# Second layer's first shift and scale: weighting and k-sum moved from TensorE to GpSimd

### What does this kernel compute?

```python
mod_ctx = (jax.nn.silu(c_ctx) @ w_mod[layer] + b_mod[layer])[None, None, :]
mod_lat = (jax.nn.silu(c) @ w_mod[layer] + b_mod[layer])[:, None, :]
sh1, sc1, g1, sh2, sc2, g2 = jnp.split(mod, N_MOD, axis=-1)
h = _rms_norm(x, norm1_w) * (1.0 + sc1) + sh1
...
h2 = _rms_norm(x, norm2_w) * (1.0 + sc2) + sh2
x = x + g2 * _conv_ffn(h2, w_up, conv_w, conv_b, w_down)
```

### What was edited?

GpSimd itself now multiplies each loaded block of weights with the two vectors' values, which stand one per partition, and sums the eight blocks of a vector in SBUF. This makes two accumulators of 128 x 1024, one for each token group. TensorE only sums these over the partitions, with a constant that has ones in one column (`pick`). The blocks are loaded one at a time into one buffer, and each has its multiplication waited for before the next block is loaded. TensorE's pieces move later: the first vector's sum stands after the up-projection of chunk 1, the second's after that of chunk 2; the turns stand after the down-projection of chunk 1 and within that of chunk 2. The program has 60 arithmetic instructions of 128 x 1024 more on GpSimd: 32 multiplications and 28 additions.

```diff
+        pick = sb("pick", [P, 2, 32])
...
+        m_acc = m_next[:, 2:4, :]
...
             def next_half(L, v, h):
                 if L < 1:
-                    pe.wait_ge(next_in, 64 * (2 * v + h + 1))
-                    for k in range(4 * h, 4 * h + 4):
-                        ins = mod_products(mod_ps, m_next[:, k % 4, :], k)
-                    ins.then_inc(next_used, 1)
+                    if h == 0:
+                        pe.wait_ge(next_acc, 30 * v + 30)
+                        for i in range(2):
+                            for j in range(4):
+                                ins = mm(mod_ps[32 * j:32 * j + 32, :], pick[:, i, :], m_acc[:, i, 256 * j:256 * j + 256], i == 0, i == 1)
+                        ins.then_inc(next_used, 1)
                     if h == 1:
                         pe.wait_ge(next_rows, v + 1)
...
-                    if v < 2:
-                        next_half(L, v, 0)
+                    if v > 0:
+                        next_half(L, v - 1, 0)

                     if v < 2:
                         square_units(down, n, lambda k, first=first: pe.wait_ge(g_ok, NJ * L + first + k + 2))
-                        next_half(L, v, 1)
+                        if v == 1:
+                            next_half(L, 0, 1)
...
                         feature_job(L, u, square_cols(t), t, CHUNKS[2], (g_hi, g_lo), arrive)
+                    if u == U_DOWN[2]:
+                        next_half(L, 1, 1)
...
                         square_units(down)
-                        if L < 1:
-                            act.wait_ge(next_used, 2 * v + 2)
+                        if L < 1 and v == 1:
+                            act.wait_ge(next_used, 1)
                             act.activation(mod_rows[:, :], mod_ps, ACT.Copy).then_inc(next_rows, 1)

                 for s in range(2):
                     split(L, U_DOWN[2] + s + 1)
+                    if L < 1 and s == 0:
+                        act.wait_ge(next_used, 2)
+                        act.activation(mod_rows[:, :], mod_ps, ACT.Copy).then_inc(next_rows, 1)
...
                     if name == "n2b":
                         if L < 1:
-                            for n in range(4):
-                                if n == 0:
-                                    pool.wait_ge(h2_ok, 2 * KD)
-                                else:
-                                    pool.wait_ge(next_used, n)
-                                for k in range(4):
-                                    at = 4 * (n % 2) + k
-                                    pool.dma_start(m_next[:, k, :], w_mod_v[1, :, at, D * (n // 2):D * (n // 2) + D]).then_inc(next_in, 16)
+                            pool.wait_ge(h2_ok, 2 * KD)
+                            def next_block(m):
+                                pool.dma_start(m_next[:, 0, :], w_mod_v[1, :, m % KD, D * (m // KD):D * (m // KD) + D]).then_inc(next_in, 16)
+                            count = 0
+                            for m in range(2 * KD):
+                                v, k = m // KD, m % KD
+                                if v and k == 0:
+                                    pool.wait_ge(next_used, v)
+                                next_block(m)
+                                pool.wait_ge(next_in, 16 * m + 16)
+                                for i in range(2):
+                                    by = silu_c[:, k, i:i + 1]
+                                    to = m_acc[:, i, :] if k == 0 else m_next[:, 1 - i, :]
+                                    if k and i == 0:
+                                        pool.wait_ge(next_acc, count)
+                                    pool.tensor_scalar(to, m_next[:, 0, :], by, None, ALU.mult).then_inc(next_acc, 1)
+                                    count += 1
+                                    if k:
+                                        pool.wait_ge(next_acc, count)
+                                        pool.tensor_tensor(m_acc[:, i, :], m_acc[:, i, :], to, ALU.add).then_inc(next_acc, 1)
+                                        count += 1
+                                pool.wait_ge(next_acc, count)
```

More of the change, by code:

```diff
@@ L298, in program @@
         next_in = sem("next_in")
+        next_acc = sem("next_acc")
         next_used = sem("next_used")
@@ L2418, in _, with next_bias @@
                         rest_b(k - 1)
+                def next_bias(v):
+                    dve.wait_ge(next_turned, v + 1)
+                    add_bias(mod_next[:, KD * v:KD * v + KD, :],
+                             prm[:, C_BMOD + 48 + KD * v:C_BMOD + 48 + KD * v + KD]).then_inc(next_ok, 1)
                 first = 0
@@ L2455, in _ @@
                         square_units(down, 40)
[L2456 to L2460, removed]
+                    if v == 1 and L < 1:
+                        next_bias(0)
                 chain.link(dve.memset(sq_acc[:, :], 0.0))
@@ L2471, in _ @@
                 if L < 1:
+                    next_bias(1)
                     dve.wait_ge(next_ok, 2)
@@ L2561, in _ @@
             pool.memset(half[:, :], -0.5).then_inc(pool_chain, 1)
-            pool.wait_ge(pool_chain, 1)
+            pool.memset(pick[:, :, :], 0.0).then_inc(pool_chain, 1)
+            pool.wait_ge(pool_chain, 2)
+            for i in range(2):
+                ins = pool.memset(pick[:, i, i:i + 1], 1.0)
+            ins.then_inc(pool_chain, 1)
+            pool.wait_ge(pool_chain, 3)
             flat = lambda a, r: a.rearrange("(r n) -> r n", n=P) if r == 1 else a.rearrange("l (r n) -> (l r) n", n=P)
```

### What does the profiler show before the change?

The page is one execution under the profiler, slowest core; times in us unless marked ns, Lnnn a source line. Parts: engine busy times, 40 slices in busy tenths (PEclk is TensorE's granted clock), DMA queues, the critical chain, the costliest instruction groups (busy, mean ns, idle before and its releaser), DMA issues.

```text
span 1739.0 us, 30706 instructions
## 1 busy us (share of the span) xinstructions
PE 1679.5 (97%) x11901; PEld 1532.8 (88%) x11901; DVE 960.1 (55%) x1444; ACT 591.7 (34%) x1062; POOL 163.7 (9%) x140
## 2 busy tenths in 40 slices
PE   6999999999999999999999999999999999999998
PEld 4888885499999999999988888747999999999997
DVE  4324547857654663366563254686676466436654
ACT  5413226426322331233261232552543233213322
POOL 2010007500000000000001000462000000000000
PEclk9999999999999999999998999999999999999999
DMA  9554501023233223222233533102222312222222
GB/s 317 191 180 157 185 2 55 10 95 114 74 127 122 72 75 119 73 73 72 73 126 127 206 126 118 55 1 79 67 63 70 92 52 82 85 73 72 73 73 74
DMA packets 174340, 169.58 MB, mean 98 GB/s; under 512 B 10382, under 2 KB 160996, under 8 KB 173344
## 3 DMA queue, kind: packets, MB, share of 16 engines
q1 hardware_dynamic: 171456, 159.55, 28.8%
q0 software_dynamic: 2784, 8.65, 1.4%
HBM read 159.78 MB, written 8.39 MB: 97 GB/s over the span
## 4 chain that ended last, share of the span: by engine, by line
PE 82%; DVE 8%; DMA 3%; ACT 3%; issue 2%; SPq 1%; DVEq 0%; ACTq 0%; POOLq 0%; POOL 0%
PE psum L561 81%; DMA m_stage<-in_w_mod_dram 2%; DVE mx L2125 1%; SPq L455 1%; ACT w_hi L1398 1%; DMA m_first<-in_w_mod_dram 1%; DMA w_stage<-in_w_in_dram 1%; ACT hf L1701 1%; DVE r_bc L2142 1%; DVE w_lo L1828 1%; DVE cv L2439 0%; DVE cv L2437 0%; SPq L448 0%; DVE nbx L2137 0%; DVE o_raw L2149 0%
## 5 line engine op out<-in xcount | busy, mean ns | idle before, releaser
L561 PE MATMUL psum<-act_hi,w_hi 128*128 128x320 f32 x2048 | 502.3, 315 | 8.6 <-DVE act_lo L2160 4.3
L561 PE MATMUL psum<-act_lo,w_hi 128*128 128x320 f32 x2048 | 492.8, 310 | 0.0
L561 PE MATMUL psum<-act_hi,w_lo 128*128 128x320 f32 x2048 | 492.4, 310 | 0.0
L561 PEld LDWEIGHTS psum<-act_hi,w_hi 128*128 128x128 f32 x2048 | 349.7, 189 | 22.9 <-issue 14.9
L561 PEld LDWEIGHTS psum<-act_hi,w_lo 128*128 128x128 f32 x2048 | 350.8, 189 | 0.0
L561 PEld LDWEIGHTS psum<-act_lo,w_hi 128*128 128x128 f32 x2048 | 350.8, 189 | 0.0
L1398 ACT ACTIVATE w_hi<-w_stage 128x1024 fp32r<-128x1024 f32 x186 | 187.6, 1047 | 195.2 <-PE psum L561 131.6
L1828 DVE TENSOR_TENSOR w_lo<-w_stage,w_hi 128x1024 fp32r<-128x1024 f32 x192 | 227.6, 1222 | 39.1 <-ACT w_hi L1398 33.3
L561 PE MATMUL psum<-g_hi,w_hi 128*128 128x320 f32 x704 | 172.5, 311 | 5.3 <-DVE g_lo L2445 5.3
L561 PE MATMUL psum<-g_hi,w_lo 128*128 128x320 f32 x704 | 171.3, 310 | 0.0
L561 PE MATMUL psum<-g_lo,w_hi 128*128 128x320 f32 x704 | 171.2, 310 | 0.0
(11 more groups left out here) (277 smaller groups left out, 1958.0 us busy)
## 6 DMA issues: line engine op xcount, KB each, us to landing
w_stage<-in_w_up_dram SPq DMA_DIRECT2D x176, 256.0 KB, 3.7
m_stage<-in_w_mod_dram SPq DMA_DIRECT2D x64, 512.0 KB, 4.7
w_stage<-in_w_down_dram SPq DMA_DIRECT2D x80, 256.0 KB, 3.3
w_stage<-in_w_in_dram SPq DMA_DIRECT2D x72, 256.0 KB, 5.6
m_first<-in_w_mod_dram SPq DMA_DIRECT2D x8, 1024.0 KB, 11.2
w_stage<-in_w_out_dram SPq DMA_DIRECT2D x32, 256.0 KB, 3.7
m_next<-in_w_mod_dram POOLq DMA_DIRECT2D x16, 512.0 KB, 5.2
x_keep<-x SPq DMA_DIRECT2D x2, 2560.0 KB, 12.3
```

The source lines that it names most:

```text
L561: return pe.matmul(out, lhs, rhs, start=start, stop=stop, skip_group_check=True)
```

### How long did it take before?

| what | value |
|---|---|
| median of three runs | 1741.81 us |
| profiled execution, its own time | 1740.87 us |
| its span | 1739.0 us |
| TensorE (PE) busy | 1679.5 us, 97% |
| VectorE (DVE) busy | 960.1 us, 55% |
| ScalarE (ACT) busy | 591.7 us, 34% |
| GpSimd (POOL) busy | 163.7 us, 9% |
| mean granted TensorE clock | 0.989 |
| first layer's FFN | from about 419 us to 889 us of the span |
| `m_next` weights | 16 transfers of 512 KB, median 5.2 us to landing |
| VectorE, `w_lo` (L1828), one 128x1024 | 1222 ns |
| VectorE, `cv` L2435, L2437, L2439, one 128x641 | 614, 888, 888 ns |

### Did it help?

The edit cost 1.2% of the run time.

The changed kernel takes 1758.89 us (median of four runs, 1755.79 to 1765.94), the kernel before 1740.37 us in the same comparison: ratio 1.0118, 95% interval 1.0096 to 1.0141. It is some 18 us slower.

What follows compares the result with a forecast made beforehand. TensorE was taken to bound the kernel in the first FFN, unless VectorE's chain ends there; about +12 us of stalls and later g_lo against -5.7 us of removed products gave 1748 us, range 1735 to 1776.

Steps and rivals of the forecast that it cites:

- the slower side: The whole kernel running slower than the kernel before; chance 0.51, against 0.29 for faster and 0.20 for within 0.3%.
- The slack: In up-projections VectorE is idle about 5 us of a 14 us unit; locked time of 4 to 6 us just uses it up.
- The gain: TensorE products removed in the first FFN, less an added turn, shorten the run by 5.7 us at most, 0.3%.
- products before the first down-projection: These take TensorE 1.86 us, but removing them gives nothing, since it waits for g_lo at 494.61 anyway.
- the other three places: Behind the first down-projection 2.7 us gained, before chunk 1's down-projection 0.9 us, behind that one some 2.4 us.
- a turn added: In chunk 2 TensorE gets one more turn, costing 0.3 us.
- The cost: GpSimd's 60 added operations and VectorE block each other, with stalls and a later g_lo: about +12 us.
- a later `g_lo`: The g_lo that TensorE waits for comes later through the blocking, counted at 2 us.
- ten blocks of mostly 1 us: About ten of the sixteen blocks fall into up-projections, each stalling 0.5 to 2 us, mostly 1.
- The stall per block: Stall from each GpSimd block that falls into an up-projection: 0.5 to 2 us, mostly 1.
- The multiplications: GpSimd's added multiplications on weight blocks, put at 1.2 to 2.5 us each as an estimate.
- the forecast of 14 to 19 us: Length of one GpSimd block: some 5.7 us of load and 8 to 13 us of arithmetic.

### Why was the prediction right?

The forecast was slower, 1748 us with a range of 1735 to 1776 us; measured were 1758.89 us. The direction and the mechanism were right: GpSimd's arithmetic blocks VectorE, VectorE comes late, and TensorE waits for it, which costs more than the removed products give. The size was not: the loss is 18.5 us, and the forecast had 6.3 us (12 us of cost less 5.7 us of gain). The forecast also gave the slower side only a chance of 0.51.

**The main cause** is that GpSimd's 60 multiplications and additions read SBUF while VectorE works, and that VectorE's instructions with two SBUF inputs stand until GpSimd's instruction is nearly over. With these 60 instructions left out and all else kept, the kernel took 1736.88 us (ratio to before 0.9995) instead of 1758.89 us (ratio 1.0118). With fills in their place, which kept GpSimd busy for the same 185 us but read nothing, it took 1738.76 us (ratio 1.0009), and no convolution step with two inputs was longer than 0.892 us, where GpSimd's reads made one 2.902 us. The Trainium skill says this in "SBUF — State Buffer", section "Who interferes with whom": an instruction of VectorE with two SBUF inputs contends with a GpSimd instruction that reads SBUF, "not with one that only writes it". By that rule, the traces agree: 0.892 us at most beside fills, up to 2.902 us beside reads. The same section says that `tensor_scalar`, where its operands allow it, can enter a mode that takes both port pairs, and that VectorE in such a mode contends with GpSimd; the single-input step of the convolution is such an instruction, and went from 0.614 us to 1.469 us at most beside fills and 2.700 us beside reads, which fits. No row shows the mode itself.

**The slack was nearly used up, as the forecast said.** In the first up-projection VectorE waited 11.9 us in total for new products before its convolutions; in the changed kernel this wait was 2.8 us, and VectorE was busy 57.86 of 68 us where it had been 46.27. TensorE, which had hardly waited before, then waited in each unit (the work for one tile of hidden width) for `w_lo`, the low half of the weights, which VectorE makes.

**The gain was 5.7 us in the forecast and 6.1 us in the traces.** The step was that products before the first down-projection give nothing, since TensorE waits there anyway for `g_lo`, the low half of the activations, which VectorE makes last, and that the other three places give 2.7, 0.9 and 2.4 us, less 0.3 us for a turn added. Without the arithmetic the first FFN took 460.7 us in both kernels made so, and 466.8 us before. The wait for `g_lo` grew from 0.44 to 2.5 us, which is the 1.9 us of products that gave nothing.

**The cost was 12 us in the forecast and 18.2 us in the traces** (478.9 us in the first FFN against 460.7 us without arithmetic). The forecast counted 2 us for a later `g_lo` and ten blocks of mostly 1 us. The traces divide it so:

| part | us |
|---|---|
| stretched units of the first up-projection | 6.8 |
| longer wait for the last `g_lo` (9.95 against 2.5 us) | 7.5 |
| TensorE at half clock after that wait | 1.7 |
| GpSimd's second eight blocks | 2.2 |

The first two are the time from the FFN's first convolution to the end of that wait, 88.4 us against 74.2 us (426.8 to 515.19, 422.8 to 496.96). From there to TensorE's first sum it was 152.4 us against 150.7 us. In the low clock I see the reason, since the work is the same and TensorE ran at 0.59 for 5 us of it; the clock was not varied by itself.

**The step that was mis-sized is the wait for the last `g_lo`:** 2 us in the forecast, 7.5 us measured. GpSimd's first eight blocks still run when the six-tile chunk ends, and the instructions of VectorE's last chain meet them. With the first eight blocks started 76 us later, after that chunk, the wait was 2.5 us and the stretch 471.0 us instead of 478.9 us; the whole kernel was still 0.8% slower than before, since the next up-projection then paid, with a unit of 16.2 us. The fall of the clock in the wait was not in the forecast at all.

**The stall per block was counted as mostly 1 us; it is 1.6 to 1.8 us where it acts,** and it acts in fewer places. A unit of the first up-projection went from 14.1 to 15.7-15.9 us. The second eight blocks, with as many GpSimd instructions, cost 2.2 us: from the first sum to the second the changed kernel took 172.6 us against 170.4 us. In the up-projection that they meet, VectorE had been 58% busy where it was 68% in the first, and TensorE waited only once behind its chain, 1.6 us. So the stalls come to 9.0 us where the forecast had ten of 1 us: that sum was about right, its place wrong, and this is luck. That VectorE's greater slack is the reason for the small second cost is likely and was not tested.

**The multiplications were put at 1.2 to 2.5 us and take 2.98 us** (median), longer than the additions (2.42 us; the forecast had 2.5). The block still fits the forecast of 14 to 19 us: it repeats every 15.8 us. TensorE never waited for GpSimd's sum.

**What stays open.** The traces show +12.1 us in the first FFN, the medians +18.5 us. In each of the five kernels with TensorE's new order the change in the median is 4 to 7 us worse than in the first FFN: without arithmetic the gain is 1.8 us against 6.1 us in the FFN, with fills none against 4.0 us, and with the later start the loss is 11.0 us against 4.2 us. So 4 to 6 us of the 18.5 us come with the new order, with GpSimd's arithmetic or without it, and no term of the forecast stands for them. The mean granted clock is lower by 0.003 over 32 runs with TensorE's new order than over 43 runs of before, which is 5 us of the run as an estimate. Each trace with the new order also has a load in the second layer that TensorE waits 2.2 to 3.1 us for instead of 0.6, with the clock low beside it. The fills of the small constant ahead of the first loads were moved behind them (ratio 1.0002), so their place is not the reason; the constant and its fills put in alone gave a ratio of 1.0009 (0.9988 to 1.0029), too wide to exclude that the shifted addresses of later tiles cost something. Why the order of a few matmuls in the first layer would move a load in the second was not found.

### What carries over to other kernels?

An idle GpSimd is not free when VectorE is two thirds busy, mostly with two-input instructions on SBUF. Here VectorE's busy time grew by 48 us for 174 us more of GpSimd's, some 0.28 us for each. Compare such a growth with VectorE's slack in each stage, not over the whole run: at 55% busy over the run VectorE looked free, and in the first up-projection its chain became what TensorE waited for. Ask then where VectorE's chain ends in a wait of TensorE: the first eight blocks, which met such a chain, cost 16 us, and 7 us when they started after it; the other eight cost 2 to 3 us. And products that stand ahead of a wait for another engine can give nothing when they are removed, as the 1.9 us here.

### What did the runs show of the hardware that was not expected?

- A GpSimd multiplication with one value per partition on 128x1024 float32 took 2.98 us, more than the addition of two tensors (2.42 us); a fill took 0.95 us.
- The single-input step on VectorE (0.614 us) was lengthened even by fills of GpSimd (up to 1.469 us).
- After a wait of 9.95 us TensorE resumed at half clock: two matmuls together took 0.90 us in place of 0.56, and the granted clock was 1.00 again from 520 us on, 5 us later.
- One and the same order of TensorE's work gave 460.7 us between the marks in two kernels whose spans differed by 8 us (1734.3 and 1742.3 us). Of the 8 us, 6.7 lie ahead of the first mark (422.8 and 429.5 us), where the longer one had the lower granted clock (0.86 against 0.91 from 60 to 120 us). The runs of one kernel scatter with a standard deviation of 4 us, and the longer ones have the lower mean clock (without arithmetic 1729.85 us at 0.993, 1743.54 us at 0.986).
